# Attention by head pairs: two heads in the two halves of the matmul array, probabilities scaled before they are transposed, outputs formed transposed

### What does this kernel compute?

```python
q_c, k_c, v_c = jnp.split(h @ o_w_qkv[j], 3, axis=-1)
...
s = jnp.einsum('bhjqd,rbhjkd->bhjqrk', qb, kr).astype(jnp.float32) * scale
...
s = jnp.where(valid, s + bias.astype(jnp.float32)[None], -jnp.inf)
pr = jax.nn.softmax(s.reshape(Bsz, H, n_cb, NA_COL_BLOCK, kh * NA_KEY_COLS), axis=-1)
pr = pr.reshape(s.shape).astype(v.dtype)
o = jnp.einsum('bhjqrk,rbhjkd->bhjqd', pr, vr)
...
x = x + rmsnorm(o_c @ o_w_out[j], o_norm_mix_post[j])
```

### What does the change do?

- Scores are made for two heads at a time, with the matmuls of the even head (partitions 0 to 63) and the odd head (64 to 127) alternating in the queue, into two banks; four banks rotate.
- VectorE divides each head's probabilities by the row sums right after its exponential (`normalise`), before the transposes; TensorE's transposes wait for that.
- The output matmul has its operands swapped: the values are the stationary operand (64 columns) and the transposed probabilities stream 256 columns. The even head writes partitions 0 to 63 of the bank, the odd head 64 to 127, so the bank already holds what `turn(5)` made. `turn(5)`, and the final scaling into `xn`, are gone; `turned(5)` splits straight from these banks, its first three steps within the loop over the heads.
- The transposed probabilities have four buffers instead of two, in the space of `xn`.

```diff
--- before.py
+++ after.py
@@ -218,7 +218,7 @@
         s3 = ExitStack()
         sc = [sb(f"sc{i}", [P, NT, SEQ], F32, s3) for i in range(2)]
         pr = [sb(f"pr{i}", [P, NT, SEQ], F32, s3) for i in range(2)]
-        prT = [sb(f"prT{i}", [P, NT, SEQ], F32, s3) for i in range(2)]
+        prT = [xn[:, i // 2, (i % 2) * H:(i % 2 + 1) * H].rearrange("p (s t) -> p s t", s=NT) for i in range(4)]
         nmax = sb("nmax", [P, C_HEADS, NT], F32, s3)
         den = sb("den", [P, NT, C_HEADS], F32, s3)
         rden = sb("rden", [P, NT, C_HEADS], F32, s3)
@@ -269,7 +269,7 @@
 
         Y_BANKS = [[B[6], B[7]], [B[4], B[5]]]
 
-        TURN_BANKS = {1: [B[0], B[1], B[6], B[7]]}
+        TURN_BANKS = {1: [B[0], B[1], B[6], B[7]], 5: [B[4], B[5], B[4], B[5]]}
 
         def turn_bank(m, j):
             return TURN_BANKS.get(m, [B[6], B[7], B[6], B[7]])[j]
@@ -602,7 +602,7 @@
             load_gain(3)
             load_gain(4)
 
-            pool.wait_ge(S["oc_norm"], 4)
+            pool.wait_ge(S["turned"], 4 * 5 + 4)
             pool.dma_start(wr[:, :, :], a["o_w_router"][0].rearrange("(k p) e -> p k e", p=P)).then_inc(S["wr_in"], 16)
             pool.iota(iota_f[:, :], pattern=[[1, P]], base=0, channel_multiplier=0,
                       allow_small_or_imprecise_dtypes=True).then_inc(S["moe_consts"], 1)
@@ -917,12 +917,15 @@
                 if i:
                     h = i - 1
                     act.wait_ge(S["pt_done"], h + 1)
-                    if h >= 2:
-
-                        act.wait_ge(S["oc_done"], h - 1)
-                    A(prT[h % 2][:, :, :], B[2 + h % 2][:, :].rearrange("p (s t) -> p s t", s=NT),
+                    if h >= 4:
+
+                        q = h // 2 - 2
+                        act.wait_ge(S["turned" if q % 2 else "oc_done"], 4 * 5 + (q + 1) // 2 if q % 2 else q // 2 + 1)
+                    A(prT[h % 4][:, :, :], B[6 + h % 2][:, :].rearrange("p (s t) -> p s t", s=NT),
                       ACT.Copy).then_inc(S["pt_copied"], 1)
-            turned(5)
+                if i in (6, 10, 14):
+                    turned(5, None, ((i - 6) // 4,))
+            turned(5, None, (3,))
             ahead(U_MOE)
             post(3, bank_src, lambda k: used(act, U_WOUT1 + (1 if k < 2 else 3)), lambda: ahead(U_MOE + 1))
             norm(4)
@@ -1416,23 +1419,28 @@
 
             for c in range(6):
                 ahead(U_QKV + 2 * c + 2 + SPLIT)
+            def normalise(h):
+
+                dve.wait_ge(S["e_done"], 2 * h + 2)
+                link(dve.reciprocal(rden[:, :, h:h + 1], den[:, :, h:h + 1]))
+                for t in range(NT):
+                    ins = TS(pr[h % 2][:, t, :], pr[h % 2][:, t, :], rden[:, t, h:h + 1], None, ALU.mult)
+                ins.then_inc(S["pn_done"], 1)
+
             for h in range(C_HEADS):
-                dve.wait_ge(S["s_done"], h + 1)
+                dve.wait_ge(S["s_done"], h // 2 + 1)
                 if h >= 2:
 
                     dve.wait_ge(S["e_done"], 2 * (h - 1))
-                link(STT(sc[h % 2][:, :, :].rearrange("p t s -> p (t s)"), B[h % 2][:, :], C_HD ** -0.5,
+                link(STT(sc[h % 2][:, :, :].rearrange("p t s -> p (t s)"), B[2 * (h // 2 % 2) + h % 2][:, :], C_HD ** -0.5,
                          bias[:, h, :, :].rearrange("p t s -> p (t s)"), ALU.mult, ALU.add))
                 dve.tensor_reduce(nmax[:, h, :], sc[h % 2][:, :, :], AX.X, ALU.max, negate=True).then_inc(S["nm_done"], 1)
-            dve.wait_ge(S["e_done"], 2 * C_HEADS)
-            link(dve.reciprocal(rden[:, :, :], den[:, :, :]))
-            for half in range(2):
-                dve.wait_ge(S["oc_done"], 8 * half + 8)
-                for t in range(NT):
-                    r_ = rden[:, t, 8 * half:8 * half + 8].rearrange("p (h o) -> p h o", o=1).to_broadcast([P, 8, C_HD])
-                    TT(xn[:, t, half * H:(half + 1) * H].rearrange("p (h c) -> p h c", c=C_HD),
-                       B[4 + 2 * half + t][:, :].rearrange("p (h c) -> p h c", c=C_HD), r_, ALU.mult).then_inc(S["oc_norm"], 1)
-            turned(5)
+                if h:
+                    normalise(h - 1)
+                if h in (6, 10, 14):
+                    turned(5, None, ((h - 6) // 4,))
+            normalise(C_HEADS - 1)
+            turned(5, None, (3,))
             ahead(U_MOE)
             post(3, bank_src, lambda: ahead(U_MOE + 1))
@@ -1906,43 +1914,50 @@
                     ins.then_inc(S["unit_used"], 1)
             pe.wait_ge(S["qkv_evac"], 6)
 
-            def attn_scores(h):
-                if h >= 2:
-
-                    pe.wait_ge(S["nm_done"], h - 1)
-                p0, kt = C_HD * (h % 2), h // 2
+            def attn_scores(p):
+                if p >= 2:
+
+                    pe.wait_ge(S["nm_done"], 2 * (p - 1))
                 for t in range(NT):
-                    ins = mm(B[h % 2][:, t * SEQ:(t + 1) * SEQ], qcT[p0:p0 + C_HD, kt, t * P:(t + 1) * P],
-                             kcT[p0:p0 + C_HD, kt, :], t == 0, True)
+                    for e in range(2):
+                        r = slice(C_HD * e, C_HD * (e + 1))
+                        ins = mm(B[2 * (p % 2) + e][:, t * SEQ:(t + 1) * SEQ], qcT[r, p, t * P:(t + 1) * P],
+                                 kcT[r, p, :], t == 0, True)
                 ins.then_inc(S["s_done"], 1)
 
             def attn_turn(h):
-                pe.wait_ge(S["e_done"], 2 * h + 2)
+                pe.wait_ge(S["pn_done"], h + 1)
                 if h >= 2:
                     pe.wait_ge(S["pt_copied"], h - 1)
                 for s_ in range(NT):
                     for t in range(NT):
-                        ins = pe.transpose(B[2 + h % 2][:, s_ * SEQ + t * P:s_ * SEQ + (t + 1) * P],
+                        ins = pe.transpose(B[6 + h % 2][:, s_ * SEQ + t * P:s_ * SEQ + (t + 1) * P],
                                            pr[h % 2][:, t, s_ * P:(s_ + 1) * P], ident[:, :])
                 ins.then_inc(S["pt_done"], 1)
 
-            def attn_out(h):
-                pe.wait_ge(S["pt_copied"], h + 1)
-                for t in range(NT):
-                    for s_ in range(NT):
-                        ins = mm(B[4 + 2 * (h // 8) + t][:, (h % 8) * C_HD:(h % 8 + 1) * C_HD],
-                                 prT[h % 2][:, s_, t * P:(t + 1) * P], vc[:, s_, h * C_HD:(h + 1) * C_HD],
-                                 h % 8 == 0 and s_ == 0, s_ == NT - 1)
-                ins.then_inc(S["oc_done"], 1)
-
-            for i in range(C_HEADS + 3):
-                if i < C_HEADS:
-                    attn_scores(i)
-                if 2 <= i < C_HEADS + 2:
-                    attn_turn(i - 2)
-                if i >= 3:
-                    attn_out(i - 3)
-            turn(5, lambda: pe.wait_ge(S["oc_norm"], 4))
+            def attn_out(p):
+                pe.wait_ge(S["pt_copied"], 2 * p + 2)
+                if p >= 4 and p % 2 == 0:
+
+                    pe.wait_ge(S["hT_lo_done"], 4 * 5 + p // 2 - 1)
+                for s_ in range(NT):
+                    for e in range(2):
+                        h = 2 * p + e
+                        ins = mm(TURN_BANKS[5][p // 2][C_HD * e:C_HD * (e + 1), (p % 2) * SEQ:(p % 2 + 1) * SEQ],
+                                 vc[:, s_, h * C_HD:(h + 1) * C_HD], prT[h % 4][:, s_, :],
+                                 p % 2 == 0 and s_ == 0, s_ == NT - 1)
+                ins.then_inc(S["turned" if p % 2 else "oc_done"], 1)
+
+            attn_scores(0)
+            for p in range(C_HEADS // 2 + 1):
+                if p + 1 < C_HEADS // 2:
+                    attn_scores(p + 1)
+                if p < C_HEADS // 2:
+                    attn_turn(2 * p)
+                if p:
+                    attn_out(p - 1)
+                if p < C_HEADS // 2:
+                    attn_turn(2 * p + 1)
             square(U_WOUT1, 5)
```

More of the change, by code:

```diff
@@ L292, in trunk @@
                 "job_pe job_sub l_exp last_comb lg_done lo_ready logs_done mask_done mix_a "
-                "mix_b moe_acc moe_consts moe_init nm_done o_copied o_done oc_done oc_norm "
+                "mix_b moe_acc moe_consts moe_init nm_done o_copied o_done oc_done pn_done "
                 "out_done pT_hi_done pT_lo_done p_in p_turned ply_done pool_step pos_done pt_copied "
```

### What did one profiled run look like?

One profiled execution on the slowest core, in us unless ns is written; L12 is line 12 of the kernel. 1 busy time (PEld: TensorE's weight loads), 2 busy tenths in 40 slices (PEclk: granted clock), 3 DMA queues, 4 the chain that ended last, 5 costly groups with the idle time before them and its releaser, 6 DMA issues.

```text
span 1780.1 us, 22896 instructions
## 1 busy us (share of the span) xinstructions
PE 1673.7 (94%) x8415; PEld 1413.7 (79%) x8415; DVE 1297.1 (73%) x1149; ACT 1071.9 (60%) x1020; POOL 121.5 (7%) x132
## 2 busy tenths in 40 slices
PE   6998888999798988999999999999999999999997
PEld 6987788998696777887887887887887887887875
DVE  4698558445544236888887888888888888888885
ACT  5555343345534335776776776777767767776764
POOL 3151048000000010000000000000000000000000
PEclk9996799999897577999999999999999999999999
DMA  8431274654354013998998998998997998998960
GB/s 300 142 124 48 73 206 142 210 181 163 131 167 141 1 54 130 365 367 284 374 364 285 365 366 292 368 365 292 366 366 284 365 341 319 367 329 319 368 253 24
DMA packets 201680, 445.14 MB, mean 250 GB/s; under 512 B 7182, under 2 KB 29946, under 8 KB 201642
## 3 DMA queue, kind: packets, MB, share of 16 engines
q1 hardware_dynamic: 199434, 437.34, 69.4%
q0 software_dynamic: 2208, 7.27, 1.6%
HBM read 443.51 MB, written 1.08 MB: 250 GB/s over the span
## 4 chain that ended last, share of the span: by engine, by line
PE 81%; DVE 11%; ACT 5%; issue 2%; DMA 1%; SPq 0%; DVEq 0%; POOL 0%; ACTq 0%
PE bank L1605 79%; DVE lo L1022 4%; ACT hi L641 2%; PE bank L2011 1%; PE bank L1925 1%; DVE kT L1321 1%; ACT xn L655 1%; DVE acc L1552 1%; DVE xn L1070 1%; DMA raw<-in_e_w_in 1%; ACT L641 1%; DVE cout L1229 0%; DVE x L1078 0%; ACT y_hi L966 0%; DVE G L1290 0%
## 5 line engine op out<-in xcount | busy, mean ns | idle before, releaser
L1022 DVE TENSOR_TENSOR lo<-raw,hi 128x2048 fp32r<-128x2048 f32 x415 | 968.3, 2340 | 250.6 <-ACT hi L641 250.2
L641 ACT ACTIVATE hi<-raw 128x2048 fp32r<-128x2048 f32 x415 | 793.8, 1918 | 386.6 <-PE bank L1605 384.5
L1605 PE MATMUL bank<-hi,he_hi 128*128 128x512 f32 x896 | 362.2, 404 | 18.2 <-DVE lo L1022 15.6
L1605 PE MATMUL bank<-hi,he_lo 128*128 128x512 f32 x896 | 356.4, 398 | 0.0
L1605 PE MATMUL bank<-lo,he_hi 128*128 128x512 f32 x896 | 355.8, 397 | 0.0
L1605 PEld LDWEIGHTS bank<-hi,he_hi 128*128 128x128 f32 x896 | 170.3, 190 | 65.3 <-DVE lo L1022 25.7
L1605 PEld LDWEIGHTS bank<-hi,he_lo 128*128 128x128 f32 x896 | 169.9, 190 | 40.2
L1605 PEld LDWEIGHTS bank<-lo,he_hi 128*128 128x128 f32 x896 | 170.3, 190 | 37.0
L1605 PE MATMUL bank<-hT_hi,hi 128*128 128x256 f32 x640 | 184.4, 288 | 5.7 <-DVE lo L1022 5.7
L1605 PE MATMUL bank<-hT_lo,hi 128*128 128x256 f32 x640 | 183.5, 287 | 0.0
L1605 PE MATMUL bank<-hT_hi,lo 128*128 128x256 f32 x640 | 183.4, 287 | 0.0
(11 more groups left out here) (389 smaller groups left out, 1751.1 us busy)
## 6 DMA issues: line engine op xcount, KB each, us to landing
raw<-in_o_w_exp_gate SPq DMA_DIRECT2D x112, 1024.0 KB, 5.1
raw<-in_o_w_exp_up SPq DMA_DIRECT2D x112, 1024.0 KB, 5.2
raw<-in_o_w_exp_down SPq DMA_DIRECT2D x112, 1024.0 KB, 4.9
raw<-in_e_w_in SPq DMA_DIRECT2D x16, 1024.0 KB, 6.4
raw<-in_o_w_qkv SPq DMA_DIRECT2D x12, 1024.0 KB, 5.1
raw<-in_e_w_ffn_gate SPq DMA_DIRECT2D x11, 1024.0 KB, 5.4
raw<-in_e_w_ffn_up SPq DMA_DIRECT2D x11, 1024.0 KB, 5.4
raw<-in_e_w_ffn_down SPq DMA_DIRECT2D x11, 1024.0 KB, 4.8
```

The lines of the kernel that those rows point to most:

```text
L641: A(hi[u % SPLIT][:, :], raw[u % RAW][:, :], ACT.Copy).then_inc(S["hi_ready"], 1)
L1022: TT(lo[u % SPLIT][:, :], raw[u % RAW][:, :], hi[u % SPLIT][:, :].bitcast(F32), ALU.subtract).then_inc(S["lo_ready"], 1)
L1605: return pe.matmul(o, l, r, start=first, stop=last, skip_group_check=True)
```

### How long did it take before?

| what | value |
|---|---|
| time, median of 3 runs | 1781.05 us (1779.17 to 1782.1) |
| span of the profiled execution | 1780.1 us |
| TensorE (PE) busy | 1673.7 us, 94% of the span |
| VectorE (DVE) busy | 1297.1 us, 73% |
| ScalarE (ACT) busy | 1071.9 us, 60% |
| chain that ended last | PE 81%, DVE 11%, ACT 5% |

### What was expected?

The prediction took TensorE, at clock 0.50, to bound the kernel. Savings of 25 + 6 - 3 us, some of it lost where the array changes between halves and whole, gave about 25 us: 1757 us, range 1743 to 1772.

### What happened to the run time?

The edit saved 1.6% of the run time.

| | before | after |
|---|---|---|
| time, median | 1781.57 us (1779.17 to 1783.45) | 1750.37 us (1749.74 to 1752.23) |
| ratio after / before | | 0.9837, 95% interval 0.9821 to 0.9852 |
| span of the profiled execution | 1780.1 us | 1748.5 us |
| attention, first score to first matmul of the output projection | 558.6 to 637.3 us: 78.7 us | 558.3 to 608.0 us: 49.7 us |

The kernel became 31 us faster. 29 us of that lie in the attention, about 1.8 us in the output projection (it ran from 637.3 to 661.2 us, and now from 608.0 to 630.1), and the expert stage behind passes it all on.

What follows compares the result with a forecast made beforehand.

Steps and rivals of the forecast that it cites:

- TensorE bounds the attention, at the lower clock (0.50), 9.3 us a pair: Attention before: TensorE busy all of 590 to 600 us at clock 0.50; a pair costs 9.3 us, eight pairs 74.
- A rise of the clock: Side case in the attention: the denser stream brings the clock up, VectorE bounds at 5 us a pair, about 1745 us.
- Scores 2.0 us a pair instead of 4.0, and swapped outputs 2.0, if both overlap: Attention, per pair: scores 2.0 us and outputs 2.0 side by side, transposes 2.1; about 6.2 us in all.
- VectorE, at an estimated 4.6 us a pair, stays below TensorE: Attention: bias and maximum 1.38 us a head plus an estimated 0.9 for scaling, 4.6 a pair, below TensorE.
- 6 us behind the last output go: Between last output (631.70) and projection (637.69): scaling and transposes held it back; nearly all of these 6 us go.
- 25 us saved in the loop, 3 us lost at its ends: Attention: eight pairs take 49 us instead of 74, 25 saved; longer waits at start and end lose an estimated 3.
- The expert stage passes the gain on: Expert stage behind the attention: TensorE bounds it, so it passes on the gain of about 25 us.
- If neither half overlaps, slower, 1786 us: Attention: strongest way to slower; a pair takes 10.1 us, 6.6 us more in all, 1786 us; slower had chance 0.07.
- The middle case: Attention: only the outputs fail to overlap, while the scores do; the kernel takes about 1771 us.

### Why the time came out at 1750 us

The main cause is twofold: the scores, and likewise the outputs, of two heads run side by side in the two halves of the matmul array, and TensorE was granted its upper clock (1.00, 2.4 GHz) for most of the attention, 0.79 on average over it instead of 0.50. The attention shrank by this from 78.7 to 49.7 us.

The overlap is worth about 16 us here, with whatever of the clock goes with it: with waits that keep the two heads' scores and outputs apart, the changed kernel took 1767.9 us, 0.9927 of the kernel before instead of 0.9837. The clock came up in this kernel without the overlap too, to 0.77 on average over the attention, but only to 0.63 when the scores alone were kept apart. The other 13 us of the gain are the clock and the 6 us saved behind the last output, less what the waits for VectorE cost. Which part of the rest of the change (the swapped outputs, the early scaling, the early split) lets the clock rise stays open.

The paired scores are enough by themselves. Put alone into the kernel before, they brought it to 1744.2 us instead of 1778.5 beside it (ratio 0.9799); the granted clock went from 0.50 to 0.88 on average over the attention, and a pair of heads from 9.3 to 3.96 us. With a wait that keeps the two heads' scores apart, the median was 1781.1, that of the kernel before 1781.4. On top of the paired scores, the rest of the change taken together made the kernel about 6 us slower: the whole of it took 1750.4 us (0.9837).

Point by point:

- **TensorE bounds the attention, at the lower clock (0.50), 9.3 us a pair.** Right for the kernel before. The step that failed is that the sum kept this clock for the changed kernel. It was 0.50 in the first 10 us and in two spells behind 3.01 and 4.07 us of idle time of TensorE, and 1.00 in most of the rest; another idle time of 3 us, from 588 us on, left it at 1.00. A rise of the clock stood in the prediction as a side case, with VectorE as the bound and 1745 us; that is what happened, with more lost in waits.
- **Scores 2.0 us a pair instead of 4.0, and swapped outputs 2.0, if both overlap.** Right as sizes at that clock: 2.04 and 1.98 us. At the upper clock they took 1.13 and 1.08 us, and 2.31 and 2.21 once a wait kept the heads apart. The Trainium skill ("TensorE: Matmul & The Clock Gate", "Part 3: Packing small matmuls") says that matmuls placed in different tiles of the array run at the same time; the trace agrees, with two heads' score instructions in it starting within 13 ns of each other.
- **VectorE, at an estimated 4.6 us a pair, stays below TensorE.** The size was near: 0.69 + 0.69 for bias and maximum and 0.16 + 0.62 for the scaling are 2.16 us a head, 4.3 a pair. But TensorE's work for a pair was 1.13 + 1.08 + 1.3 = 3.5 us at the upper clock, so VectorE was the bound: from 570 to 574 us, at the upper clock, it was busy 1.93 us of every 2.00, and TensorE waited 15.5 us for scaled probabilities over the whole attention. With the scaling left out the kernel was 8.2 us faster (ratio 0.9782 instead of 0.9837). This is where the change gave back part of what it had gained.
- **6 us behind the last output go.** Right: from the last output's end to the projection there were 631.70 to 637.69 us, and now none. The price of it is the early scaling, 8.2 us by the run without it, and the early split of the output: at its three places in the loop TensorE stood idle 3.0, 3.0 and 4.1 us. On balance the trade seems a loss of a few microseconds, in keeping with the 6 us by which the paired scores alone are better; the late scaling beside the rest of the change was not run.
- **25 us saved in the loop, 3 us lost at its ends.** From 558.6 to 631.7 it was 73.1 us, and now 49.7: 23.4 us saved, near the 22 of the sum, but reached in another way: a doubled clock instead of 6.2 us a pair at the lower one, less the waits for VectorE. That two errors nearly cancelled is luck. The loss that the prediction took off, about 3 us, for the array's changes between halves and whole cannot be told apart: scores, transposes and outputs followed one another at 583.28, 584.35 and 584.93 us with no idle time of TensorE in the trace.
- **The expert stage passes the gain on.** Right: its first matmul came at 689.99 us before and at 658.96 after, 31.0 us earlier, and the whole span is 31.6 us shorter.
- **If neither half overlaps, slower, 1786 us.** With both kept apart by waits the changed kernel took 1767.9 us: the clock swung between 0.5 and 1.0 instead of staying low. This price was too high. The middle case, that the outputs alone do not overlap (1771 us), was not run.

How the 34 us of the paired scores divide between the clock and the shorter scores can be estimated. The kernel with paired but separated scores took 1757 us in three of ten executions, with a mean granted clock of 0.957 to 0.959 instead of 0.939 to 0.945. Beside the 1781.4 us of the kernel before, the clock is then worth some 24 us, and the overlap at that clock, from ratio 0.9864 to 0.9799, some 11. In the kernel before, the overlap also seems to make the rise dependable: the clock came up in four of four executions with it and in three of ten without. Why these three differ from the seven stays open.

### What carries over to other kernels?

Where matmuls use only half of the array's rows, queue those of the two halves next to each other first, before anything else is rearranged: here these few lines gave 34 us, more than the whole rewrite. Read the granted clock beside the busy share; a TensorE that is busy 10 us of 10 at clock 0.50 may have half its time to give, and once it does, the next engine sets the pace: cost that engine at the upper clock before moving work onto it. And when an experiment is to take an overlap away, look in the trace whether it is gone.

### What did the runs show of the hardware?

- In the kernel before, TensorE was busy without a gap from 570 to 630 us and kept the lower clock (0.50, 1.2 GHz) from 560 to 640 us. What it did there was scores on half the rows, outputs with 64 columns streamed, and transposes. With the scores of two heads paired and overlapped, and outputs and transposes as they were, the clock was 1.00 from 568 to 588 us without a break.
- The Trainium skill ("TensorE: Matmul & The Clock Gate", "Part 1: The HAM clock gate") gives a half and a full rate as the two states to be seen. These traces agree: 0.50 and 1.00 are all that stretches without a change show, and the same eight output instructions took 1.98 and 1.08 us.
- A program can sit on the edge between the two: one kernel, in the same set of runs, gave 1757 us three times, at a mean granted clock of 0.957 to 0.959, and 1777 to 1786 seven times, at 0.939 to 0.945.
- Two heads' matmuls in separate halves overlapped whether the program wrote them alternating or head after head, four instructions each (1.13 and 1.14 us for eight scores at the upper clock; 2.31 with a wait between). Whether the matmuls run ahead of one another on the chip, or are put in another order on the way to it, these runs do not show.
